# A hybrid mLSTM / HGRN2 decoder layer on eight cores: the launch loads in another order, and x tile n-3 squared in step n of the output projection

## The chip, the cores and the metric

One Trainium2 chip, eight of its cores, one launch. Every core runs the same program on its own share: one prompt sequence of 2048 tokens and 16 of the 128 sample sequences with 8 tokens each. Nothing is exchanged between cores. The metric is the device time of the slowest core in microseconds (us).

## The reference, cut to what matters

For the prompt tokens and the sample tokens the layer computes

```
xn   = rmsnorm(x, g_norm)
proj = xn @ w_in                      # 1024 -> 7 x 1024
xm, zm, om, fh, qh, ih, zh = split(proj)
hm   = mLSTM group: conv(xm), silu, q/k/v, gates, chunkwise recurrence,
       layernorm, * sigmoid(om), + skip, * silu(zm)
oh   = HGRN2 group: recurrence with f = lb + (1 - lb) sigmoid(fh),
       rmsnorm, * silu(zh)
y    = rmsnorm(x + concat(hm, oh) @ w_out, g_final)
```

Both recurrences also return their final states. `rmsnorm` divides a row of 1024 by the root of its mean square. For the change two such norms matter: the first one, on x ahead of `w_in`, and the last one, on y.

## The kernel before

A core works in two passes, p = 0 and p = 1. Pass 0 takes the first eight tiles of 128 prompt tokens, pass 1 the other eight and the tile of sample tokens. A pass has three stages: `hgrn(p)` (projections f, q, v, z, x and the HGRN2 recurrence), `mlstm(p)` and `out_proj(p)`. The program of every engine is written out by hand, one function per engine, and engines meet only by semaphores and at the end of each stage (`stage_end`, `stage_arrive`). In each engine's queue the order is the order of the code.

x tiles go through a chain of their own, called norm here, once for each tile i of pass p:

- SP loads the tile (128 x 1024, f32, 512 KB) into a ring of six buffers `xtH` for pass 0 (L2123) and of three buffers `xtO` for pass 1 (L2195, L2201). A buffer is loaded anew after VectorE has read it (`v_norm`, "xsb").
- ScalarE squares it and sums the squares (`norm`, L905 to L909) into `ss1`.
- GpSimd makes the root of the mean (`roots_x`, L1874 and L1877) into `rs1`.
- VectorE scales the tile to bf16 (`norm_in`, L1340).
- TensorE transposes it in eight pieces (L448).
- VectorE multiplies by the norm's weight and writes it to `xnT` (`norm_out`, L1345).

At launch GpSimd issues the first weight load `load_w(0, 0)` (its f and q blocks), makes its constants (`const`, L1891 to L1914), then takes the roots of tiles 0 to 7, with further weight loads behind tiles 2, 4, 6 and 7. A weight load carries two blocks of 128 columns: 1 MB of f32 is read and written as 512 KB of bf16. SP issues x tiles 0 to 5, then ten small loads (the vectors in `small_loads` and the gate bias twice), then x tiles 6 and 7. VectorE's `const2` (from L1318) needs the small loads; it stands behind the norms of all eight tiles. ScalarE's `const` and then its first tanh (L1059) follow from it. TensorE goes: transposes of tiles 0 to 3, f projection of unit 0 (L680, eight matmuls), transposes of tiles 4 to 7, f of unit 1, q of both units, then the v tokens (L726), whose first output takes the PSUM bank of f's unit 0.

In `out_proj(0)` the steps are n = 8 hf + i, with hf the half of the 1024 output columns and i the tile. In step n TensorE makes y (16 matmuls, L665), VectorE adds x to it (L1836), ScalarE squares the sum (L1285) and, in the second half, makes the root of the final norm (L1289, L1292), for which VectorE adds the two halves' sums (L1846); VectorE scales the tile one step later (L1856) and SP stores it. The norms of pass 1's nine x tiles are laid between: ScalarE squares x tile n-4 in steps 4 to 12, ahead of the square of y; VectorE scales tile n-4 in the same steps, ahead of the add; TensorE transposes tile n-5 behind y; VectorE writes tile n-5 to `xnT` behind the add.

```
                        if p == 0 and 4 <= n < 13:
                            norm_in(1, n - 4)
                        if hf == 0:
                            e.wait_ge(*d_yx[i].at(p))
                        e.wait_ge(*p_fin.at(p, i, hf))
```

These are VectorE's lines (L1831 to L1835); the change leaves them as they are.

Of the kernel before, what the change touches and what calls it, by code (L numbers as in the profile page):

```python
# [71 lines left out]
def build_program(table):  # L72
# [42 lines left out]
    with ExitStack() as st:  # L115
# [3 lines left out]
        def sig(name, step=1):  # L119
            return Sig(nc, st, name, table, step)  # L120
# [167 lines left out]
        a_norm, v_norm, p_norm, g_norm = sig("a_norm"), sig("v_norm"), sig("p_norm"), sig("g_norm")  # L288
# [21 lines left out]
        def tiles(p):  # L310
            return 8 if p == 0 else 9
# [49 lines left out]
        def w_last(p, kind, n):  # L361

            last = len(units(p)) - 1
            if kind in "fqz":
                return p_chain.at(p, n, kind, last)
            if kind == "x":
                return p_xm.at(p, n, last)
            if kind == "v":
                return p_vtok.at(p, n // 4, tiles(p) - 1)
            if kind == "m":  # L370
                return p_proj.at(p, n, "kT", last) if n > 0 else p_proj.at(p, 0, "k", tiles(p) - 1)
            return p_zo.at(p, (n // 2) * len(units(p)) + last, n % 2, kind[0])
# [522 lines left out]
        def scalar_program(e):  # L895
# [9 lines left out]
            def norm(p, i):  # L905
                e.wait_ge(*d_x[i % XT[p]].at(p, i))
                if i > 0:
                    e.wait_ge(*a_norm.at(p, i - 1))
                e.activation(out=junk[p][:], in_=xt[p][i % XT[p]][:], func=AF.Square, accum_out=ss1[:, i:i + 1]).then_inc(*a_norm.up(p, i))  # L909
# [365 lines left out]
            def out_proj(p):  # L1275
                for hf in range(2):
                    for i in range(tiles(p)):
                        if hf + i > 0:
                            e.wait_ge(*(a_fin.at(p, i - 1, hf) if i > 0 else a_fin.at(p, tiles(p) - 1, 0)))
                        n = 8 * hf + i  # L1280
                        if p == 0 and 4 <= n < 13:
                            norm(1, n - 4)
                            e.wait_ge(*a_norm.at(1, n - 4))
                        e.wait_ge(*v_fin.at(p, i, hf))
                        e.activation(out=junk4[:, 0:512], in_=Y[:, i, hf * 512:(hf + 1) * 512], func=AF.Square, accum_out=ss4[:, hf, i:i + 1]  # L1285
                                     ).then_inc(*a_fin.up(p, i, hf))
                        if hf == 1:
                            e.wait_ge(*v_fin.at(p, i, "ss"))
                            e.activation(out=ss4[:, 0, i:i + 1], in_=ss4[:, 0, i:i + 1], func=AF.Ln, scale=1.0 / 1024.0, bias=epsc[:, 0:1]  # L1289
                                         ).then_inc(*a_fin.up(p, i, "ln"))  # L1290
                            e.wait_ge(*a_fin.at(p, i, "ln"))
                            e.activation(out=ss4[:, 0, i:i + 1], in_=ss4[:, 0, i:i + 1], func=AF.Exp, scale=-0.5).then_inc(*a_fin.up(p, i, "rs"))  # L1292

            for p in range(2):
                hgrn(p)
                stage_end(e, END["hgrn%d" % p])
                mlstm(p)
                stage_end(e, END["mlstm%d" % p])
                out_proj(p)
                stage_end(e, END["fin%d" % p])  # L1300
# [569 lines left out]
        def gpsimd_program(e):  # L1870
            def roots_x(p, i):

                e.wait_ge(*a_norm.at(p, i))
                e.tensor_scalar(out=rs1[:, i:i + 1], in0=ss1[:, i:i + 1], scalar1=1.0 / 1024.0, scalar2=EPS, op0=ALU.mult, op1=ALU.add  # L1874
                                ).then_inc(*g_norm.up(p, i, "ms"))
                e.wait_ge(*g_norm.at(p, i, "ms"))
                e.tensor_tensor(out=rs1[:, i:i + 1], in0=rs1[:, i:i + 1], in1=mhalf[:, 0:1], op=ALU.pow).then_inc(*g_norm.up(p, i))  # L1877

            def load_w(p, j):

                if j > 29:
                    p, j = p + 1, j - 30
                if p == 2:
                    return
                for r in range(2 * j, 2 * j + 2):
                    if 30 * p + j >= 5:
                        e.wait_ge(*(w_last(p, *wseq[r - 10]) if r >= 10 else w_last(p - 1, *wseq[r + 50])))
                e.dma_start(out=wr[:, 2 * j % 10:2 * j % 10 + 2].rearrange("p b k n -> p (b k n)"),  # L1888
                            in_=w_seq_d[:, 2 * j:2 * j + 2, :].rearrange("p b n -> p (b n)")).then_inc(*d_w[j % 5].up(30 * p + j))
# [209 lines left out]
                        elif d == 3:  # L2099
                            skips(p, hh, u)  # L2100

            load_w(0, 0)
            const()
            for i in range(8):
                roots_x(0, i)
                if i in (2, 4, 6, 7):
                    load_w(0, {2: 1, 4: 2, 6: 3, 7: 4}[i])
            for p in range(2):
# [10 lines left out]
        def sync_program(e):  # L2119
            for i in range(8):  # L2120
                if i > 5:
                    e.wait_ge(*v_norm.at(0, i - 6, "xsb"))
                e.dma_start(out=xtH[i % 6][:], in_=x_d[i]).then_inc(*d_x[i % 6].up(0, i))  # L2123
                if i == 0:
                    e.dma_start(out=gcol[:], in_=gcol_d).then_inc(*d_gcol.up())
                if i == 5:
                    for a, b in small_loads:
                        e.dma_start(out=a[:], in_=b).then_inc(*d_const.up())
                    e.dma_start(out=bg[:], in_=bg_d).then_inc(*d_const.up())
                    e.dma_start(out=bgf[32:36, :], in_=bg_d).then_inc(*d_const.up())  # L2130
# [88 lines left out]
        with nc.Block() as block:  # L2219
            block.tensor(tensor_program)  # L2220
            block.scalar(scalar_program)
            block.vector(vector_program)
            block.gpsimd(gpsimd_program)
            block.sync(sync_program)
# [80 lines left out]
```

## Time and profile before

| | |
|---|---|
| runs shown | 1127.97 and 1108.66 us, median 1118.31 |
| profiled execution | 1111.7 us |
| its span on the slowest core (core 3) | 1110.1 us |
| spans of the eight cores | 1094.5 to 1110.1 us |
| TensorE matmul busy | 914.9 us, 82% of the span |
| VectorE, ScalarE, GpSimd busy | 58%, 49%, 34% |
| chain that ended last, by engine | PE 54%, DVE 17%, issue 13%, ACT 6%, DMA 4%, POOL 3% |

The profile shows one execution on its slowest core, in us from the start of the span. PE is TensorE, DVE is VectorE, ACT is ScalarE, POOL is GpSimd, SP is the engine that issues most loads and stores; a q behind a name is its sequencer. L680 is line 680 of the kernel before. q1 is the DMA queue that SP feeds, q0 the one that GpSimd feeds. "Chain" means the chain of waits: from the last instruction back, at each step to what released it.

### The profile page before, as it was taken

Reading aid. Unit: us, or ns where it says so; the run is one execution under the profiler, and the core shown is the slowest. Engines: PE = TensorE matmul, PEld = TensorE weight load, DVE = VectorE, ACT = ScalarE, POOL = GpSimd, SP = SyncE. Lnnn points to the kernel's source line nnn. Section 1 sums busy time; section 2 is a strip of 40 time slices with the busy share of each in tenths; the row PEclk is TensorE's granted clock in tenths of the full one; section 3 lists DMA queues with packets and bytes.
Section 4 is the critical chain, followed back from the end, with each engine's and each line's share of the span. In section 5 each row is a group of like instructions: output and inputs, shape, how many; then the busy total and the mean of one; then the engine's idle time right before and its main releaser. Section 6 shows DMA issues by size and latency. Waiting matters only on the chain.

```text
span 1110.1 us, 22205 instructions; the slowest of 8 cores (1094.5 to 1110.1 us)
## 1 busy us (share of the span) xinstructions
PE 914.9 (82%) x5358; PEld 493.5 (44%) x5358; DVE 642.6 (58%) x1444; ACT 538.9 (49%) x1078; POOL 373.0 (34%) x456
## 2 busy tenths in 40 slices
PE   3899888887778886978998988888785678787797
PEld 2346444443344442434454555455453444444343
DVE  4333555655256676456246676666754577887535
ACT  3453555555365452345456655566444454353133
POOL 5012322222223455210113443433440365555500
PEclk9898999998889997999989989999887899898899
DMA  9291222322129325634335335544340865432654
GB/s 213 39 190 20 39 40 39 43 41 33 20 31 163 56 39 125 201 119 152 58 61 114 63 77 115 117 99 92 73 101 18 172 139 116 136 98 99 136 176 169
DMA packets 78806, 106.35 MB, mean 96 GB/s; under 512 B 4731, under 2 KB 63739, under 8 KB 78558
## 3 DMA queue, kind: packets, MB, share of 16 engines
q0 software_dynamic: 16960, 39.85, 24.4%
q1 hardware_dynamic: 61726, 65.08, 18.7%
q8 instruction: 53, 0.87, 0.3%
q14 instruction: 67, 0.55, 0.2%
HBM read 117.78 MB, written 26.98 MB: 130 GB/s over the span
## 4 chain that ended last, share of the span: by engine, by line
PE 54%; DVE 17%; issue 13%; ACT 6%; DMA 4%; POOL 3%; DVEq 2%; POOLq 0%; ACTq 0%; SPq 0%
PE bank L680 22%; PE bank L665 6%; PE bank L726 5%; PE bank L775 3%; DMA s_wr<-w_seq 2%; PE bank L712 2%; DVE s_AC L1623 2%; PE bank L756 2%; PE bank L757 1%; PE bank L476 1%; DVE s_t1t L1503 1%; DVE s_SG L1680 1%; PE bank L743 1%; DMA s_xtH<-x 1%; ACT s_junk L909 1%
## 5 line engine op out<-in xcount | busy, mean ns | idle before, releaser
L680 PE MATMUL bank<-s_xnT,s_wr 128*128 128x384 bf16 (+1 forms) x1920 | 420.7, 369 | 32.4 <-ACT s_v L965 9.6
L680 PEld LDWEIGHTS bank<-s_xnT,s_wr 128*128 128x128 bf16 x1920 | 185.8, 103 | 198.3 <-issue 78.0
L1680 DVE SCALAR_TENSOR_TENSOR s_SG<-s_SG,s_Rt,bank 128x128 f32<-128x128 f32 x128 | 44.2, 345 | 153.3 <-PE bank L757 107.3
L1144 ACT ACTIVATE s_Stt<-s_SG,s_Rt 128x128 f32<-128x128 f32 x120 | 47.7, 397 | 158.5 <-DVE s_SG L1680 156.5
L1935 POOL TENSOR_TENSOR s_SQ<-s_Oh 128x384 bf16<-128x384 f32 (+1 forms) x40 | 38.7, 968 | 158.1 <-ACT s_Oh L1156 148.7
L775 PE MATMUL bank<-s_Stt,s_QMf 128*128 128x128 f32 x240 | 57.0, 321 | 29.0 <-ACT s_Stt L1144 28.8
L1888 POOL DMA_DIRECT2D s_wr<-w_seq x60 | 35.4, 590 | 120.3 <-PE bank L680 65.8
L1946 POOL TENSOR_TENSOR s_On<-s_Oh,s_ssh 128x384 bf16<-128x384 f32 (+1 forms) x40 | 39.7, 1005 | 107.2 <-ACT s_ssh L1169 87.2
L1285 ACT ACTIVATE s_junk<-s_Y 128x512 bf16<-128x512 f32 x34 | 21.4, 630 | 90.0 <-DVE s_Y L1836 45.1
L1926 POOL TENSOR_TENSOR s_QMf<-s_QS,s_A 128x512 f32<-128x512 bf16 (+2 forms) x40 | 43.8, 1104 | 55.2 <-ACT s_Rt L1099 49.6
L991 ACT ACTIVATE s_Cd<-s_CF,s_DECb 128x257 bf16<-128x257 f32 x60 | 30.8, 513 | 61.6 <-DVE s_CF L1451 56.5
L726 PE MATMUL bank<-s_wr,s_xnT 128*128 128x512 bf16 x272 | 59.0, 379 | 0.0
L775 PEld LDWEIGHTS bank<-s_Stt,s_QMf 128*128 128x128 f32 x240 | 38.4, 202 | 45.1 <-issue 39.9
L2050 POOL TENSOR_TENSOR s_XA<-s_t1t,s_zb 128x768 bf16<-128x768 f32 (+1 forms) x20 | 37.1, 1854 | 51.1 <-DVE s_t1t L1508 41.1
L1623 DVE TENSOR_TENSOR_SCAN s_AC<-s_msk,s_A 128x384 f32<-128x384 bf16 (+1 forms) x40 | 39.9, 1048 | 24.0 <-ACT s_A L1086 23.9
L1669 DVE TENSOR_TENSOR s_ATsb<-bank,s_cmask 128x128 bf16<-128x128 f32 x128 | 36.1, 282 | 23.7 <-PE bank L757 22.9
L1451 DVE SCALAR_TENSOR_TENSOR s_CF<-s_CF,s_DECb,bank 128x257 f32<-128x257 f32 x64 | 30.7, 480 | 28.6 <-PE bank L540 27.0
L771 PE MATMUL bank<-s_vtok,s_ATsb 128*128 128x128 bf16 x128 | 28.8, 225 | 21.8 <-DVE s_ATsb L1669 21.6
L1649 DVE SCALAR_TENSOR_TENSOR s_KM<-s_A,s_AC 128x384 bf16<-128x384 f32 (+1 forms) x40 | 27.9, 712 | 22.4 <-ACT s_AC L1106 22.4
L726 PEld LDWEIGHTS bank<-s_wr,s_xnT 128*128 128x128 bf16 x272 | 26.6, 98 | 32.0
L2041 POOL TENSOR_SCALAR s_hn<-s_numh,s_w 128x256 bf16<-128x256 f32 x68 | 37.5, 561 | 4.7 <-POOL s_w L2029 4.7
L712 PE MATMUL bank<-s_XA,s_dg 128*128 128x512 bf16 (+2 forms) x160 | 37.1, 357 | 1.1 <-ACT s_ZS L1075 1.0
(271 smaller groups left out, 1929.0 us busy)
## 6 DMA issues: line engine op xcount, KB each, us to landing
s_wr<-w_seq POOLq DMA_DIRECT2D x60, 512.0 KB, 6.3
s_Y<-x SPq DMA_DIRECT2D x17, 512.0 KB, 7.6
y<-s_Y SPq DMA_DIRECT2D x17, 512.0 KB, 2.7
s_Sst<-sS SPq DMA_DIRECT2D x16, 512.0 KB, 5.0
sSo<-s_Sst SPq DMA_DIRECT2D x16, 512.0 KB, 4.0
s_Cst<-sC SPq DMA_DIRECT2D x16, 512.0 KB, 4.0
sCo<-s_Cst SPq DMA_DIRECT2D x16, 512.0 KB, 3.1
s_xtO<-x SPq DMA_DIRECT2D x9, 512.0 KB, 4.2
```

The costliest lines, as they stand in the source:

```text
L665: m = e.matmul(banks[b][:, :], lhsT=src_[:, kc % 8, i * 128:(i + 1) * 128], rhs=wo[:, (kc + 8) % 16, :], start=kc == 0, stop=kc == 15)
L680: m = e.matmul(banks[b][:, 0:n], lhsT=wr[:, slot, k, :], rhs=xnT[:, k, c0:c0 + n], start=k == 0, stop=k == 7)
L712: m = e.matmul(banks[b][:, 0:n], lhsT=dg[kc % 2][:, j, :], rhs=XA[:, kc, c0 + j + 1:c0 + j + 1 + n], start=j == 0, stop=j == 3)
L726: m = e.matmul(banks[b][:, :], lhsT=xnT[:, k, i * 128:(i + 1) * 128], rhs=wr[:, s0_:s0_ + 4, k, :], start=k == 0, stop=k == 7)
L775: m = e.matmul(banks[bo][:, oc], lhsT=QMf[h % 2][:, cs], rhs=Stt[i % 2][:], start=False, stop=True)
L1144: e.activation(func=AF.Copy, out=Stt[i % 2][:], in_=SG[:, h, :], scale=Rt[h % 2][:, i:i + 1]).then_inc(*a_tile.up(p, h, i, "St"))
L1623: e.tensor_tensor_scan(out=AC[:, c0:c0 + n], data0=msk64[:, c0:c0 + n], data1=A3[:, c0:c0 + n], initial=0.0, op0=ALU.mult, op1=ALU.add).th ...
L1680: e.scalar_tensor_tensor(out=SG[:, h, :], in0=SG[:, h, :], scalar=Rt[h % 2][:, i:i + 1], in1=banks[ringU.of("u", p, h, i)][:, 0:128], op0= ...
L1926: e.tensor_tensor(out=QMf[h % 2][:, c0:c0 + n], in0=QS[:, c0:c0 + n], in1=A3[:, c0:c0 + n], op=ALU.mult).then_inc(*g_chain.up(p, h, "QMf", u))
L1935: e.tensor_tensor(out=SQ[:, 0:t1 - t0, :], in0=Oh[:, o:o + t1 - t0, :], in1=Oh[:, o:o + t1 - t0, :], op=ALU.mult).then_inc(*g_post.up(p, h ...
L1946: e.tensor_tensor(out=On[u % 2][:, 0:t1 - t0, :], in0=Oh[:, o:o + t1 - t0, :], in1=ssh[:, h % 2, t0:t1].unsqueeze(2).to_broadcast([128, t1 ...
L2041: e.tensor_scalar(out=hn[k % 2][:, j, :], in0=numh[:, num_slot(p, k, j), 0:256], scalar1=w4[:, k % 2, 4, j:j + 1], scalar2=w4[:, k % 2, 3, ...
```

## The change

Three edits. GpSimd's first weight load moves from ahead of the constants to behind the roots of x tile 0. SP's small loads move from behind x tile 5 to behind x tile 7. In `out_proj(0)` ScalarE squares x tile n-3 in steps 3 to 11, where it squared tile n-4 in steps 4 to 12.

```diff
@@ scalar_program, out_proj
                         n = 8 * hf + i
-                        if p == 0 and 4 <= n < 13:
-                            norm(1, n - 4)
-                            e.wait_ge(*a_norm.at(1, n - 4))
+                        if p == 0 and 3 <= n < 12:
+                            norm(1, n - 3)
+                            e.wait_ge(*a_norm.at(1, n - 3))
                         e.wait_ge(*v_fin.at(p, i, hf))
@@ gpsimd_program
-            load_w(0, 0)
             const()
             for i in range(8):
                 roots_x(0, i)
+                if i == 0:
+                    load_w(0, 0)
                 if i in (2, 4, 6, 7):
                     load_w(0, {2: 1, 4: 2, 6: 3, 7: 4}[i])
@@ sync_program
                 if i == 0:
                     e.dma_start(out=gcol[:], in_=gcol_d).then_inc(*d_gcol.up())
-                if i == 5:
+                if i == 7:
                     for a, b in small_loads:
```

On ScalarE, at the start of `out_proj(0)`, L1285 is the square of a half of y and L909 the square of an x tile of pass 1 (L991 and L1002 end the stage ahead):

```order
 L991 ACTIVATE s_Cd<-s_CF,s_DECb 128x257
 L1002 ACTIVATE s_numh<-bank 128x257
-L1285 ACTIVATE s_junk,s_ss<-s_Y 128x512 x4
+L1285 ACTIVATE s_junk,s_ss<-s_Y 128x512 x3
 L909 ACTIVATE s_junk,s_ss<-s_xtO 128x1024
 L1285 ACTIVATE s_junk,s_ss<-s_Y 128x512
```

The first x tile now follows three squares of y instead of four, and so does each later one by one step.

In SP's queue at launch, in the kernel before (`xtH` is a buffer of the x tiles, the others are the small loads):

```order
L2123 DMA s_xtH<-x 128x1024
L2125 DMA s_gcol<-gcol 128x8
L2123 DMA s_xtH<-x 128x1024 x5
L2128 DMA s_cwcol<-cwcol 128x32
L2128 DMA s_cbcol<-cbcol 128x8
L2128 DMA s_mlncol<-mlncol 128x8
```

and in the kernel after:

```order
L2124 DMA s_xtH<-x 128x1024
L2126 DMA s_gcol<-gcol 128x8
L2124 DMA s_xtH<-x 128x1024 x7
L2129 DMA s_cwcol<-cwcol 128x32
L2129 DMA s_cbcol<-cbcol 128x8
L2129 DMA s_mlncol<-mlncol 128x8
```

Seven x tiles instead of five stand between the norm's weight and the first small load. The last two of them wait for VectorE to free their buffers, and the small loads are queued behind that wait.

In GpSimd's queue at launch (`wr` holds the weights, `rs` is the root of an x tile):

```order
 L1874 TENSOR_SCALAR s_rs<-s_ss 128x1
 L1877 TENSOR_TENSOR s_rs<-s_rs,s_mhalf 128x1
+L1888 DMA s_wr<-w_seq 128x2048
 L1874 TENSOR_SCALAR s_rs<-s_ss 128x1
 L1877 TENSOR_TENSOR s_rs<-s_rs,s_mhalf 128x1
```

The load that was ahead of all constants now stands between the roots of tile 0 and of tile 1.

## Rows read from the trace of the kernel before

**Rows 1.** Chain of waits, 0 to 80 us: start us, us, what.
```profile
1.96 0.42 SPq L2123
2.43 10.86 DMA s_xtH<-x
...
40.38 27.63 PE bank L726 x128
```

**Rows 2.** Timeline of the launch: start us, us, instructions, idle time before and releaser.
```profile
1.57 0.78 POOL L1888 DMA_DIRECT2D s_wr<-w_seq  x1 [0.88 <-POOLq L73]
...
8.44 0.58 POOL L1877 TENSOR_TENSOR s_rs<-s_rs,s_mhalf 128x1 f32<-128x1 f32 x1
...
12.10 1.06 ACT L909 ACTIVATE s_junkH<-s_xtH 128x1024 bf16<-128x1024 f32 x1 [4.18 <-DMA s_xtH<-x]
...
14.41 0.75 DVE L1340 TENSOR_SCALAR s_xsbH<-s_xtH,s_rs 128x1024 bf16<-128x1024 f32 x1 [4.53 <-POOL s_rs L1877]
...
21.95 3.57 PE L680 MATMUL bank<-s_xnT,s_wr 128*128 128x512 bf16 x8 [1.91 <-DVE s_xnT L1345]
...
32.64 0.15 DVE L1318 TENSOR_TENSOR s_lbc<-s_lbp 128x8 f32<-128x8 f32 x1
...
37.41 1.08 ACT L1059 ACTIVATE s_A<-bank 128x512 f32<-128x512 f32 x2
```

**Rows 3.** DMA queues (packets, MB, share): 6 to 8, 12 to 14, 32 to 34 us.
```profile
q0 software_dynamic: 43, 0.18, 62.8%
q1 hardware_dynamic: 47, 0.19, 38.9%
...
q1 hardware_dynamic: 189, 0.69, 98.3%
...
q0 software_dynamic: 73, 0.24, 63.5%
```

**Rows 4.** The weight tile wr, 0 to 60 us.
```profile
DMA to landing us min/median/max: 8.4/10.0/15.4
```

**Rows 5.** Chain of waits in the output projection of pass 0.
```profile
465.57 0.69 DVE s_Y L1836
...
467.28 1.16 ACT s_junk L909 x2
...
470.32 0.69 DVE s_Y L1836
```

**Rows 6.** TensorE's timeline in the output projection of pass 0.
```profile
461.44 0.61 PE L448 MATMUL bank<-s_identb,s_xsbO 128*128 128x128 bf16 x8 [0.37 <-issue]
461.88 1.89 PE L665 MATMUL bank<-s_woA,s_mixB 128*128 128x512 bf16 x8
463.61 1.89 PE L665 MATMUL bank<-s_woA,s_XA 128*128 128x512 bf16 x8
...
510.43 1.89 PE L665 MATMUL bank<-s_woB,s_XA 128*128 128x512 bf16 x8
```

**Rows 7.** VectorE's timeline in the output projection of pass 0.
```profile
460.89 0.68 DVE L1836 TENSOR_TENSOR s_Y<-bank,s_Y 128x512 f32<-128x512 f32 x1
...
503.07 0.75 DVE L1340 TENSOR_SCALAR s_xsbO<-s_xtO,s_rs 128x1024 bf16<-128x1024 f32 x1 [1.85 <-POOL s_rs L1877]
...
506.73 0.68 DVE L1836 TENSOR_TENSOR s_Y<-bank,s_Y 128x512 f32<-128x512 f32 x1
```

**Rows 8.** The tile buffers xtO: count, ns min/median/max, first and last start.
```profile
L2201 SPq DMA_DIRECT2D s_xtO<-x x6: 327/328/328, 461.0 to 486.8; - x6
...
DMA to landing us min/median/max: 2.9/3.9/9.6
```

**Rows 9.** DMA of the whole core, 17 to 18 us.
```profile
DMA packets 566, 0.26 MB, mean 262 GB/s; under 512 B 512, under 2 KB 512, under 8 KB 566
```

**Rows 10.** DMA queues, 63.0 to 63.5 us.
```profile
q0 software_dynamic: 17, 0.07, 74.6%
q1 hardware_dynamic: 63, 0.03, 25.9%
```

## The prediction

> **What bounds the kernel now.** I read the table of times first: the profiled execution took 1111.7 us and its slowest core's span is 1110.1, so 1.6 us lie outside the span. Then the page's slices and its chain by line: TensorE is busy 82% of the span, and what keeps it from more is many short waits; no single line holds the time. The change touches two stretches, the first 40 us and the output projection of the first pass (some 60 us from 454 us), so I read each by its own chain and timeline.
>
> At launch the chain is one transfer, 10.86 us of waiting for an x tile, then short pieces on ScalarE, GpSimd and VectorE; from 40.38 us TensorE runs without a break [rows 1]. In the timeline ScalarE comes to x tile 1 only at 12.10 us, after 4.18 us of idle time, although its load was issued at 1.96 [rows 1, 2]. The first weight load, w0, was issued just before, at 1.57. The queue shares say why: from 6 to 8 us the weights' queue q0 takes 62.8% of the DMA time and the x tiles' queue q1 38.9%, at nearly equal packet counts (43 and 47). From 12 to 14 q1 has the engines alone and moves 0.69 MB [rows 3]. So one weight block in front holds the x tiles up by some 5 us.
>
> In the output projection of pass 0 the chain goes round the engines in every step: VectorE adds y of step n, ScalarE squares it, then squares x tile n-3, GpSimd makes its root, VectorE scales that tile and only then adds y of step n+1. From 465.57 to 470.32 this ring takes 4.75 us [rows 5]. TensorE needs less: its transposes start at 461.44, the two halves of y at 461.88 and 463.61, so 0.44 + 2 x 1.73 = 3.90 us a step, and then it waits for VectorE's scaled tile [rows 6]. Later steps, with two small ScalarE operations more, are longer: nine steps from 460.89 to 506.73, 5.09 on average [rows 7].
>
> **The projection, term by term.** No instruction is added or removed. ScalarE's square of tile n-3 now stands ahead of the square of y(n), where tile n-4 stood; VectorE still scales tile n-4 in step n. So a whole step lies between square and scaling, and the ring is opened: the same chain may now take two steps, 2.5 us for each. The next limits are TensorE with 3.90 and VectorE, whose own work in the fullest kind of step is 503.07 to 506.73, 3.66 us [rows 7]. TensorE is left as the bound.
>
> From its transposes at 461.44 it has ten groups of transposes (0.44 each, the group of the convolution rows taken as one of them) and ten y tiles (3.45 each): 4.4 + 34.5 = 38.9, end at 500.3. Before, the last half starts at 510.43 and takes 1.89, end at 512.3 [rows 6]. The ceiling is a gain of 12.0 us.
>
> What is late next is x. SP refills a tile buffer after VectorE has scaled the tile three before. The first refill is issued at 461.0, behind seven other loads of 512 KB; landing takes 2.9 us at least, 3.9 at the median, 9.6 at most [rows 8]. ScalarE now wants that tile right after the square of y(5), at about 465. With 9.6 us it is there at 470.7, it is scaled about 2.8 us later (square, roots, scaling), at 473.5, and TensorE, which without waits wants it at 473.1, loses 0.4. From then on a refill is issued about 2 us after the add of some step and lands 3.9 later; ScalarE comes for it two steps and 0.8 = 8.6 us after that add. So refills are hidden as long as one takes under 6.6 us. For the first of them, and for VectorE lying only 0.24 us a step below TensorE, I take off 1.0: **11.0 us**. The bounds are 5 (every refill at 9.6 us, worked out as rival 2, less 2 for a badly placed table load) and 12.2.
>
> The end of the stage keeps its form: VectorE and ScalarE finish the last tiles, all engines meet, TensorE has done four weight blocks ahead. It only moves earlier. The y stores stand behind the x refills in SP's order as before, and move with them.
>
> **Launch, term by term.** Behind the change q1 runs alone until w0 starts. At 0.69 MB in 2 us an x tile of 0.52 MB takes 1.5 us, so tile 1 is there at about 7 us instead of 12. GpSimd ends the roots of tile 0 at 9.02 as before, issues w0 in 0.78, and does the roots of tile 1 until about 10.7. VectorE scales tile 1 at about 10.8 instead of 14.41 [rows 2]. From there to the first projection at 21.95 the chain is VectorE's own work on four tiles, 7.5 us, and stays. So the projection could start 3.6 us earlier, at 18.3, if w0 is in. A weight load lands 8.4 us after its issue at the least and 10.0 at the median [rows 4]: issued at 9.0 it is there at 17.4 to 19.0. That is just in time, or 0.7 late.
>
> Against it speak the small loads. They now stand behind x tile 7 and its wait on VectorE, and are issued from about 12 to 21 us. So far they pass while q0 is idle: 512 packets under 512 B from 17 to 18 us, about 1000 in all. Beside a busy q0 small packets go far slower: 63 of q1 beside 17 of q0 in the half microsecond from 63.0, some 126 a microsecond [rows 9, 10]. About 1000 of them, following x tile 7 (in at about 21.7), need 8 us or more beside the weights, which run to nearly 34 us [rows 3] since the sum of the bytes is what it was. I put the end of the small loads between 29 and 35.
>
> The Trainium skill (DMA: Bandwidth & Descriptors, Queues, rings and completion order) says that a DMA engine alternates between the queue rows it has work for, a whole packet at a time. The equal counts of [rows 3] agree, for large packets. Taken strictly, one small packet for one weight packet, the last small load would land only after the last weights, at about 35 us, and the launch would gain nothing.
>
> VectorE takes the constants at 32.64, ScalarE's first tanh follows at 37.41 and takes about 0.6 us (two take 1.08, overlapping); it frees the bank for which TensorE comes at 40.38 [rows 1, 2]. From constants to free bank it is 5.4 us, so with the constants at time C TensorE goes on at max(40.4 - 3.6, C + 5.4). C up to 31.4 costs nothing; C = 35.0 eats all of the gain; C = 37 costs 2 us. I take C = 32.5: **2.5 us**, between -2 and 4.5.
>
> **Sum.** 11.0 + 2.5 = 13.5 us from 1111.7: 1098.2, rounded 1098. Behind both places nothing is tied to a fixed moment; the rest is shifted. The two runs shown lie at 1108.66 and 1127.97, and their median of 1118.31 is 0.6% above the profiled execution; I predict on the latter's footing. A measurement of this kernel can tell about 2% from no change, and 1.2% lies inside that.
>
> **Rivals.**
> 1. The small loads swallow the launch. For it: the alternation of the queues. Against it: q0 should have a gap while the last weight load waits for the roots of tile 7. With C at 35 to 37 the gain is 11.0 - 0 to 2, the time 1101 to 1103. Chance 0.27.
> 2. Refills bound the projection. A cycle over three tiles is landing + 3.2 us (square, roots, scaling, issue). At 9.6 us this is 12.8 / 3 = 4.3 a step against 5.09, so nine steps save 7, and with 2.5 at launch the time is 1102, with less there 1105. Against it: the later x loads find q1 nearly empty. Chance 0.10.
> 3. The same mechanism on the slower side: with a landing of over 12.1 us the step is longer than 5.09. At 14 us it is 5.7, nine steps cost 5.6 us, and with nothing gained at launch the time is 1117. ScalarE's wait for x then holds y's own square as well. No x load in [rows 8] is so late. Chance 0.03.
> 4. The ring opens, but TensorE does not follow, since something that the ring concealed (banks, the order of VectorE's small operations) sets 4.7 us a step: nine steps save 3.5, with the launch 6.0, time 1106. Chance 0.05.
> 5. Both places at their ceilings, 1111.7 - 12.2 - 4.5 = 1095, and a steadier TensorE clock behind them, so that the time ends under 1089.5. Chance 0.07.
>
> The forecast itself has 0.48. The range goes from 1089, for rival 5, to 1111, for rivals 2 and 4 and the scatter of the runs. Faster by over 2%: 0.07; within 2%: 0.91; slower by over 2%: 0.02.
>
> **What would show it.** Projection right: the chain of that stretch is mainly TensorE's y lines, VectorE no longer waits for the roots, y steps take 3.9 to 4.2 us, and the last y half ends some 47 us after the stage's meeting instead of 59. Wrong: ScalarE waits for x tiles in steps 6 and later, or steps stay at 4.7. Launch right: ScalarE squares x tile 1 at about 8 us, the first projection starts at about 18.3, the first tanh between 34 and 38. Wrong: the first projection waits for its weights, or TensorE stands ahead of the v tokens while VectorE waits for constants. The whole is wrong if both stretches gain as said and the span does not.

## The result, and the profile after

| | before | after |
|---|---|---|
| median of the runs | 1109.91 us (10 runs) | 1098.17 us (11 runs) |
| ratio, with its 95% interval | | 0.9888 [0.9871, 0.9905] |
| profiled execution | 1111.7 us | 1099.3 us |
| its span on the slowest core | 1110.1 us | 1097.7 us (core 2) |
| spans of the eight cores | 1094.5 to 1110.1 | 1082.6 to 1097.7 |

The changed kernel is faster by 1.12%, some 12.4 us. That is inside the 2% which a measurement of this kernel is taken to tell from no change, but the interval of the ratio does not reach 1. Some executions are disturbed, with one die at a lower granted clock and a longer time; ratios here and below are formed without them, so two medians divided can differ from them a little.

All edits only move work. So two stretches are read again, the output projection and the launch, each with its beginning and its end. One more table is worked out from the timelines: for each core of a profiled execution the start of an instruction, and then the mean over the eight cores. One core is not enough at launch, since the cores differ there by several us.

### The output projection of pass 0

The chain of waits on core 2 of the changed kernel (start us, us, what), to be set against [rows 5]:

```profile
455.07 5.54 DMA s_xtO<-x
...
464.27 0.61 PE bank L448 x8
464.88 3.45 PE bank L665 x16
...
503.71 0.47 issue
```

Where VectorE, ScalarE and GpSimd stood in turn, the chain is now TensorE alone from its first transposes to the end of the stage. The share of L665 in the chain that ended last went from 6% of the span to 9%. This is the changed kernel's line:

```profile
PE bank L680 22%; PE bank L665 9%; PE bank L726 5%; PE bank L775 3%; DMA s_wr<-w_seq 3%; PE bank L712 2%; DMA s_xtH<-x 2%; PE bank L756 2%; DVE s_AC L1623 2%; PE bank L757 1%; PE bank L476 1%; PE bank L743 1%; DVE s_SG L1680 1%; DVE s_t1t L1503 1%; POOL s_SQ L1935 1%
```

TensorE's timeline in the same stretch, against [rows 6]:

```profile
464.27 0.61 PE L448 MATMUL bank<-s_identb,s_xsbO 128*128 128x128 bf16 x8 [1.67 <-DVE s_xsbO L1340]
464.71 1.89 PE L665 MATMUL bank<-s_woA,s_mixB 128*128 128x512 bf16 x8
466.44 1.89 PE L665 MATMUL bank<-s_woA,s_XA 128*128 128x512 bf16 x8
468.17 0.61 PE L448 MATMUL bank<-s_identb,s_xsbO 128*128 128x128 bf16 x8
...
501.82 1.89 PE L665 MATMUL bank<-s_woB,s_XA 128*128 128x512 bf16 x8
504.18 5.36 PE L680 MATMUL bank<-s_xnT,s_wr 128*128 128x384 bf16 x32 [0.47 <-issue]
```

From one group of transposes to the next it is 468.17 - 464.27 = 3.90 us. From the first transposes to the end of the last y half it is 501.82 + 1.89 - 464.27 = 39.4 us, where the prediction counted 38.9.

ScalarE does wait for x tiles, at the squares of the first four of them (3.08, 0.78, 2.19 and 2.37 us, in steps 3 to 6). The last two of these rows, and the line on the landing of the tile buffers xtO, to be set against [rows 8]:

```profile
467.70 1.06 ACT L909 ACTIVATE s_junk<-s_xtO 128x1024 bf16<-128x1024 f32 x1 [2.19 <-DMA s_xtO<-x]
...
472.09 1.06 ACT L909 ACTIVATE s_junk<-s_xtO 128x1024 bf16<-128x1024 f32 x1 [2.37 <-DMA s_xtO<-x]
```

```profile
DMA to landing us min/median/max: 2.9/5.0/9.5
```

Landing has become slower at the median (5.0 us against 3.9), and VectorE still waits for the roots that follow those squares. The question is whether TensorE feels it. The view of VectorE's scaling line L1340 in this stretch answers that, in the changed kernel:

```profile
its engine sat idle before it (us, times) until:
  POOL s_rs L1877: 11.7, 4
who waited for it (us, times):
  PE bank L448: 1.7, 1
```

and in the kernel before:

```profile
its engine sat idle before it (us, times) until:
  POOL s_rs L1877: 25.5, 9
who waited for it (us, times):
  PE bank L448: 8.3, 7
```

VectorE waited nine times and now waits four times; TensorE waited for it seven times and now waits once, at the stage's start. The other waits are on engines with time to spare. Measured over all cores from SP's first load of an xtO tile (right behind the engines' meeting) to the first projection of the next stage (L680), the stretch has shrunk from 59.7 us on average (59.2 to 60.8) to 48.3 (47.7 to 49.1): 11.4 us. All of it lies behind the first transposes. They start 8.4 us after that load in both kernels, on the mean of the cores; from there to the end of the last y half it was 50.9 us and is 39.4.

### The launch

The chain on core 2, 0 to 80 us, against [rows 1]:

```profile
1.06 3.97 DMA s_xtH<-x
...
11.53 13.70 DMA s_xtH<-x
...
38.59 27.64 PE bank L726 x128
```

One long wait for an x tile has been replaced by another. It was tile 2, squared at 13.42 right behind tile 1 (10.86 us in the chain); it is now tile 7, the last one, with 13.70. The timeline, against [rows 2]:

```profile
7.64 1.06 ACT L909 ACTIVATE s_junkH<-s_xtH 128x1024 bf16<-128x1024 f32 x1
8.59 1.02 POOL L1888 DMA_DIRECT2D s_wr<-w_seq  x1
10.70 0.76 DVE L1340 TENSOR_SCALAR s_xsbH<-s_xtH,s_rs 128x1024 bf16<-128x1024 f32 x1 [1.21 <-POOL s_rs L1877]
19.39 3.57 PE L680 MATMUL bank<-s_xnT,s_wr 128*128 128x512 bf16 x8 [3.08 <-DMA s_wr<-w_seq]
25.37 1.06 ACT L909 ACTIVATE s_junkH<-s_xtH 128x1024 bf16<-128x1024 f32 x1 [3.88 <-DMA s_xtH<-x]
31.14 0.17 DVE L1318 TENSOR_TENSOR s_lbc<-s_lbp 128x8 f32<-128x8 f32 x1
31.75 6.83 PE L680 MATMUL bank<-s_xnT,s_wr 128*128 128x512 bf16 x23 [1.86 <-DVE s_xnT L1345]
```

Tile 1 is squared at 7.64 instead of 12.10 and scaled at 10.70 instead of 14.41; the first projection starts at 19.39 instead of 21.95 (and waits for w0). But tile 7 is squared only at 25.37. The queues on this core, first 16 to 18 us, then 26 to 28 (packets, MB, share):

```profile
q0 software_dynamic: 55, 0.20, 69.8%
q1 hardware_dynamic: 60, 0.24, 33.5%
...
q0 software_dynamic: 72, 0.24, 70.5%
q1 hardware_dynamic: 853, 0.06, 29.3%
```

At 16 to 18 us x packets take turns with weight packets, as they did before the change at 6 to 8 us [rows 3]. The small loads pass mostly in the 2 us from 26 (853 of their some 1000 packets), 746 of them from 26 to 27, where q0 has only 52.0%. This core's constants start at 31.14, with nothing to wait for in them.

Core 5 of the same execution shows the other outcome. There tile 7 came earlier, VectorE stood ahead of its constants, and TensorE ahead of the v tokens:

```profile
33.94 0.17 DVE L1318 TENSOR_TENSOR s_lbc<-s_lbp 128x8 f32<-128x8 f32 x1 [3.83 <-DMA s_bgf<-bg]
```

```profile
39.46 3.13 PE L726 MATMUL bank<-s_wr,s_xnT 128*128 128x512 bf16 x9 [2.24 <-ACT s_A L1059]
```

The constants at 33.94 and 5.4 us make 39.3, and TensorE goes on at 39.46.

Between f of unit 1 and the v tokens TensorE has 24 matmuls without a break, and they don't take the same time on every core. This is TensorE on core 2 and on core 0 (window, length, busy and matmuls recorded in it, granted clock as a share of full speed, DMA share, GB/s):

```profile
31.75:38.40 6.65, 6.65 (x23) 0.74 0.25 42
30.80:38.90 8.10, 8.10 (x25) 0.63 0.29 58
```

On both, the granted clock is the lower of its two levels (0.50) at first and the full one later: it rises between 35 and 36 us on core 2 and between 36 and 37 us on core 0. So core 0 had f of unit 1 a microsecond earlier and the v tokens half a microsecond later.

Over all eight cores, the mean starts in us (f0 and f1 are the f projections of units 0 and 1; "waited" counts the cores whose VectorE stood for the last small load; v is the first matmul of the v tokens, behind which no engine sees the launch any more; "stage" is the stretch of the output projection measured above). The rows of the experiments stand here too:

| kernel | f0 | tile 7 squared | f1 | waited | v | stage |
|---|---|---|---|---|---|---|
| before | 22.3 | 23.9 | 33.1 | 0 | 40.3 | 59.7 |
| after | 19.7 | 25.6 | 31.6 | 2 | 39.2 | 48.3 |
| g0, after once more | 19.5 | 25.9 | 31.9 | 4 | 39.4 | 48.4 |
| e1, projection only | 22.5 | 25.1 | 33.0 | 0 | 40.1 | 48.4 |
| e2, launch only | 20.1 | 27.0 | 33.1 | 1 | 40.0 | 59.9 |
| e3, w0 only | 19.4 | 29.5 | 36.4 | 0 | 43.7 | 59.9 |
| e4, small loads only | 22.5 | 22.3 | 33.2 | 6 | 41.3 | 59.8 |
| f1, x tile n-2 | 20.0 | 26.9 | 32.9 | 2 | 40.2 | 48.6 |
| f2, first x tiles earlier | 20.1 | 27.0 | 33.0 | 1 | 40.6 | 48.2 |
| f3, weights late | 19.9 | 26.0 | 32.1 | 0 | 39.2 | 48.7 |
| f4, f2 and f3 | 19.8 | 25.4 | 31.5 | 0 | 38.7 | 48.7 |
| g1, weights late, small loads last | 19.6 | 22.2 | 30.4 | 5 | 39.4 | 48.3 |
| g2, small loads by ScalarE, weights late | 21.0 | 24.5 | 31.7 | 0 | 38.7 | 48.3 |
| g3, small loads by ScalarE | 20.8 | 27.5 | 33.6 | 0 | 40.7 | 48.6 |

Between v and the engines' meeting ahead of the output projection lie 412.1 us before and 412.8 after, so nothing large is lost or gained on the way. But from one execution to another this mean goes from 409.4 (e4) to 414.8 (e3), which is more than the launch edits move.

### The profile page after: what moved, and what is told of

It is laid out like the page before. It is cut to its first block, busy times and chain, and to the rows that moved or that the text cites. A ratio compares the mean times of both kernels' runs of the same rounds, so it can differ in the third digit from the quotient of the medians.

```text
span 1097.7 us, 22152 instructions; the slowest of 8 cores (1082.6 to 1097.7 us)
## 1 busy us (share of the span) xinstructions
PE 905.7 (83%) x5305; PEld 493.0 (45%) x5358; DVE 643.0 (59%) x1444; ACT 538.4 (49%) x1078; POOL 374.9 (34%) x456
## 4 chain that ended last, share of the span: by engine, by line
PE 57%; DVE 15%; issue 12%; DMA 5%; ACT 5%; POOL 3%; DVEq 2%; POOLq 0%; ACTq 0%; SPq 0%
PE bank L680 22%; PE bank L665 9%; PE bank L726 5%; PE bank L775 3%; DMA s_wr<-w_seq 3%; PE bank L712 2%; DMA s_xtH<-x 2%; PE bank L756 2%; DVE s_AC L1623 2%; PE bank L757 1%; PE bank L476 1%; PE bank L743 1%; DVE s_SG L1680 1%; DVE s_t1t L1503 1%; POOL s_SQ L1935 1%
## 5 line engine op out<-in xcount | busy, mean ns | idle before, releaser
L680 PE MATMUL bank<-s_xnT,s_wr 128*128 128x384 bf16 (+1 forms) x1889 | 413.9, 367 | 36.2 <-ACT s_v L965 10.1
L680 PEld LDWEIGHTS bank<-s_xnT,s_wr 128*128 128x128 bf16 x1920 | 185.6, 102 | 199.5 <-issue 79.0
L1935 POOL TENSOR_TENSOR s_SQ<-s_Oh 128x384 bf16<-128x384 f32 (+1 forms) x40 | 39.2, 981 | 156.6 <-ACT s_Oh L1156 147.6
L991 ACT ACTIVATE s_Cd<-s_CF,s_DECb 128x257 bf16<-128x257 f32 x60 | 30.8, 513 | 60.3 <-DVE s_CF L1451 55.3
L1285 ACT ACTIVATE s_junk<-s_Y 128x512 bf16<-128x512 f32 x34 | 21.4, 630 | 73.0 <-POOLq L318 43.5
L1623 DVE TENSOR_TENSOR_SCAN s_AC<-s_msk,s_A 128x384 f32<-128x384 bf16 (+1 forms) x40 | 39.9, 1048 | 23.6 <-ACT s_A L1086 23.6
L1669 DVE TENSOR_TENSOR s_ATsb<-bank,s_cmask 128x128 bf16<-128x128 f32 x128 | 36.2, 283 | 24.6 <-PE bank L757 23.9
L771 PE MATMUL bank<-s_vtok,s_ATsb 128*128 128x128 bf16 x128 | 28.6, 224 | 19.9 <-DVE s_ATsb L1669 19.8
L977 ACT ACTIVATE s_zb<-bank 128x384 bf16<-128x384 f32 (+1 forms) x40 | 21.3, 532 | 35.9 <-PE bank L680 26.3
```

What stands on the lines that cost most here:

```text
L680: m = e.matmul(banks[b][:, 0:n], lhsT=wr[:, slot, k, :], rhs=xnT[:, k, c0:c0 + n], start=k == 0, stop=k == 7)
L1623: e.tensor_tensor_scan(out=AC[:, c0:c0 + n], data0=msk64[:, c0:c0 + n], data1=A3[:, c0:c0 + n], initial=0.0, op0=ALU.mult, op1=ALU.add).th ...
L1935: e.tensor_tensor(out=SQ[:, 0:t1 - t0, :], in0=Oh[:, o:o + t1 - t0, :], in1=Oh[:, o:o + t1 - t0, :], op=ALU.mult).then_inc(*g_post.up(p, h ...
```

## The experiments

Every kernel computes the whole layer. They ran in three groups; the kernel before had medians of 1114.53, 1112.8 and 1113.07 us beside them. The first group takes the change apart, the second looks for what limits each of the two places now, the third tests a second theory of the launch.

### First group: the change taken apart

**e1, the projection edit alone**, on the kernel before:

```diff
-                        if p == 0 and 4 <= n < 13:
-                            norm(1, n - 4)
-                            e.wait_ge(*a_norm.at(1, n - 4))
+                        if p == 0 and 3 <= n < 12:
+                            norm(1, n - 3)
+                            e.wait_ge(*a_norm.at(1, n - 3))
```

> The kernel before with the projection edit alone. Theory A (two terms that add, the projection the large one): steps of y at 3.90 us from TensorE, ratio 0.990 to 0.992, some 9 to 11 us faster. Rival B (the launch gives more than half of what was gained, or the projection's gain is given back behind the stage): ratio above 0.994, though the steps are at 3.9.

Measured: 1100.3 us, ratio 0.9886 [0.9865, 0.9907], that is 12.7 us of 1114.53 less. The stage took 48.4 us. TensorE's timeline has the step of the changed kernel, 476.15 - 472.25 = 3.90 us:

```profile
472.25 0.61 PE L448 MATMUL bank<-s_identb,s_xsbO 128*128 128x128 bf16 x8
...
476.15 0.61 PE L448 MATMUL bank<-s_identb,s_xsbO 128*128 128x128 bf16 x8
```

This edit alone gives as much as the whole change, within what can be told apart. Expected were 9 to 11 us.

**e2, the two launch edits alone:**

```diff
-            load_w(0, 0)
             const()
             for i in range(8):
                 roots_x(0, i)
+                if i == 0:
+                    load_w(0, 0)
...
-                if i == 5:
+                if i == 7:
                     for a, b in small_loads:
```

> The kernel before with both launch edits and not the projection's. Theory A: v tokens 1 to 2 us earlier on most cores, ratio 0.997 to 1.000, so 0 to 3 us faster. Rival B: ratio 0.993 or lower. In the trace the first f projection should wait for its weights at about 19.4 us, f of unit 1 for x tile 7 at about 25, and on one or two cores VectorE should wait for the last small load.

Measured: 1114.49 us, ratio 0.9983 [0.9966, 1.0], so 1.9 us less with an interval of about 1.9 on either side. The v tokens start at 40.0 on average, against 40.3 before, where 1 to 2 us had been expected; tile 7 came at 27.0 instead of about 25.

**e3, only w0 moved** (the first part of that diff):

> The kernel before with only the first weight load moved behind the roots of x tile 0; the small loads stay behind x tile 5. If the small loads' new place is what costs the launch its gain (theory S), this one gains more than both edits: v tokens at 37 or earlier, ratio 0.996 or lower, and no core waits for constants. If x tile 7 is the bound (theory X), tiles 6 and 7 are issued later here (14 us and on, behind the small loads), land later than 25 us, and the v tokens start no earlier than with both edits, at 39 to 40 us; ratio 0.999 to 1.001.

Measured: 1118.31 us, ratio 1.0032 [1.0017, 1.0046], slower by 3.6 us. The v tokens start at 43.7, 3.4 us late. That is theory X's direction, but beyond the 39 to 40 us it allowed. The small loads stand ahead of tiles 6 and 7 here, and w0 runs beside them. SP's queue on core 4 shows that the two last x loads took 4.01 us to issue, the second alone 3.03:

```profile
10.37 4.01 SPq L2124 DMA_DIRECT2D s_xtH<-x  x2
```

and in the chain of that core the wait for tile 6, the first of these two, is the longest piece of the launch:

```profile
10.37 18.40 DMA s_xtH<-x
```

**e4, only the small loads moved** (the second part):

> The kernel before with only the small loads moved behind x tile 7; the first weight load stays in front. Both theories: x tile 1 still lands at about 12 us, so the first f projection stays at about 22; tiles 6 and 7 come some 2 us earlier but were not waited for. v tokens at 40 us, ratio 0.999 to 1.002. If the small loads can be late by themselves, constants wait for a small load on some cores and those v tokens start after 41 us.

Measured: 1112.39 us, ratio 0.999 [0.9974, 1.0005], no difference. Tile 7 is early (22.3), but on six cores the constants are late. Core 0:

```profile
37.11 0.17 DVE L1318 TENSOR_TENSOR s_lbc<-s_lbp 128x8 f32<-128x8 f32 x1 [3.92 <-DMA s_bgf<-bg]
```

```profile
42.61 3.61 PE L726 MATMUL bank<-s_wr,s_xnT 128*128 128x512 bf16 x16 [1.49 <-ACT s_A L1059]
```

37.11 and the 5.4 us from constants to free bank make 42.5, as measured (42.61). What follows from e3 and e4: the launch edits are not two gains that add up. Each, alone, makes the v tokens later, by 3.4 and by 1.0 us, and together they leave them about where they were.

### Second group: what limits the two places now

**f1, one step further ahead:** the changed kernel, but ScalarE squares x tile n-2 in step n.

```diff
-                        if p == 0 and 3 <= n < 12:
-                            norm(1, n - 3)
-                            e.wait_ge(*a_norm.at(1, n - 3))
+                        if p == 0 and 2 <= n < 11:
+                            norm(1, n - 2)
+                            e.wait_ge(*a_norm.at(1, n - 2))
```

> The changed kernel with x tile n-2 squared in step n, one step further ahead. If TensorE is now the bound of the projection (theory P), nothing is left to gain: steps of y stay at 3.90, the stage stays at 47.7 to 49.1 us from its meeting to the next f projection, ratio 0.987 to 0.990. If ScalarE's ring still held a part (rival R), the stage is over 1 us shorter. If ScalarE's wait for x in early steps hurts, it is longer by 1 us or more.

Measured: 1100.37 us, ratio 0.9886 [0.9861, 0.9911]; stage 48.6 against 48.3. Starting earlier still gives nothing, as it must be if TensorE's own 3.90 us set the step.

**f2, the first x tiles ahead of y's:** one wait of TensorE is left in the changed kernel, 1.67 us ahead of its first transposes, for a tile whose load shares the queue with y's rows.

```diff
                 stage_end(e, END["mlstm%d" % p])
+                if p == 0:
+                    for i in range(3):
+                        e.dma_start(out=xtO[i][:], in_=x_d[x_row(1, i)]).then_inc(*d_x[i].up(1, i))
                 for i in range(5, tiles(p)):
-                    if p == 0:
-                        e.dma_start(out=xtO[i - 5][:], in_=x_d[x_row(1, i - 5)]).then_inc(*d_x[i - 5].up(1, i - 5))
```

> The changed kernel with SP loading x tiles 0 to 2 of pass 1 ahead of the three last tiles of y's own x. In the changed kernel TensorE waited 1.67 us ahead of its first transposes (464.27), for a tile that landed 5.54 us after the stage's meeting. Theory P: TensorE is the bound in all steps but this one, so the wait shrinks to under 0.8 us and the stage by 0.5 to 1.5 us, ratio 0.987 to 0.989. Rival: the add of tile 5 now waits for its x instead, and the stage is the same.

Measured: 1101.68 us, ratio 0.9906 [0.9879, 0.9934]; stage 48.2. Nothing gained, where 0.5 to 1.5 us of the stage had been expected. The wait itself hardly moved: on the mean of the cores it is 0.77 us, against 0.87 in the changed kernel and 0.85 in the kernel before. The tile that TensorE waits for, x tile 0, stood first behind the meeting already, and the edit only moves tiles 1 and 2 and y's rows behind it. So f2 does not show what taking this wait away would give.

**f3, weights late:** in the changed kernel w0 stays behind the roots of tile 0, weight loads 1 to 4 go behind the roots of tiles 4, 5, 6, 7, and the small loads go back behind tile 5. The theory (X) was that tile 7 is late only because three weight loads run beside it.

```diff
-                if i in (2, 4, 6, 7):
-                    load_w(0, {2: 1, 4: 2, 6: 3, 7: 4}[i])
+                if i in (4, 5, 6, 7):
+                    load_w(0, {4: 1, 5: 2, 6: 3, 7: 4}[i])
...
-                if i == 7:
+                if i == 5:
```

> The changed kernel with the small loads back behind x tile 5 and the second to fifth weight load behind the roots of tiles 4, 5, 6 and 7 instead of 2, 4, 6 and 7. Theory X (the launch is bound by x tile 7, which shares the DMA engines with the weights): tile 7 lands at 20 to 22 us instead of 25, f of unit 1 starts at about 30 us, the v tokens at 36.5 to 38, ratio 0.985 to 0.988. Theory S (the late place of the small loads was the main cost): v tokens no earlier than in the changed kernel on cores that did not wait for constants, so 38 to 39; then the rise is from the small loads alone. If the weights become late, TensorE waits for them at the v tokens.

Measured: 1099.34 us, ratio 0.988 [0.9851, 0.991]. X in this form fell: tile 7 was squared at 26.0 on average, not at 20 to 22. On core 2, ScalarE waited for it:

```profile
26.28 1.06 ACT L909 ACTIVATE s_junkH<-s_xtH 128x1024 bf16<-128x1024 f32 x1 [2.85 <-DMA s_xtH<-x]
```

and the queues of 14 to 16 us say what was in front of it, with a single weight load, w0, in flight:

```profile
q0 software_dynamic: 65, 0.27, 90.9%
q1 hardware_dynamic: 98, 0.04, 10.2%
```

q1 sends 98 packets that hold 0.04 MB together, so nearly all of them are small loads. They get through in turns with packets of the weights, and the x tiles behind them in the same queue wait. The v tokens came at 39.2, as in the changed kernel.

**f4, f2 and f3 together:**

> Both last edits on the changed kernel: weights later and small loads early at launch, x tiles first in the projection. If the parts add, ratio 0.984 to 0.987, so 2 to 4 us faster than the changed kernel.

Measured: 1100.36 us, ratio 0.9875 [0.9846, 0.9905]; stage 48.7, v at 38.7. Its ratio misses the 0.984 to 0.987 that a sum of gains would have given.

### Third group: a second theory of the launch

The theory formed after f3 (Q): whatever shares the DMA engines takes turns packet by packet, whatever its size. A small packet ahead of an x tile costs it a turn as a large one does, and a small packet behind it waits for a turn as long as the weights run. Then tile 7 is early only if neither weights nor small loads run beside or ahead of it, and the constants are early only if the small loads get their turns before the weights begin. The changed kernel ran once more beside these as the measure.

**g0, the changed kernel once more:**

> The changed kernel itself, as the measure for the three beside it. Ratio 0.988 to 0.990. v tokens at 38.5 to 41 us, so on the mean of the cores within 1 us of the kernel before.

Measured: 1097.58 us, ratio 0.9862 [0.9834, 0.989], a little under the 0.988 expected. The interval overlaps that of the result, 0.9888 [0.9871, 0.9905].

**g1, weights late** with the small loads left behind tile 7 (f3's first edit alone):

> The changed kernel (small loads behind x tile 7) with the second to fifth weight load behind the roots of tiles 4 to 7. Theory Q (x tiles 6 and 7 are late because whatever shares the engines with them, weights or small loads, takes its turn packet by packet): only the first weight load runs beside tiles 6 and 7 now, so tile 7 is there at 19 to 22 us and f of unit 1 starts at 29.5 to 31. The small loads then run beside the later weights, so several cores should wait for constants (VectorE waiting for the last small load until 32 to 36 us), and the v tokens start at 37.5 to 40; ratio 0.985 to 0.989. If tile 7 still comes after 24 us, theory Q is wrong.

Measured: 1099.88 us, ratio 0.9879 [0.9851, 0.9907]. Tile 7 at 22.2 and f1 at 30.4, the earliest of all kernels, which speaks for Q. The price came at the constants, on five cores. Core 7, the worst:

```profile
35.53 0.17 DVE L1318 TENSOR_TENSOR s_lbc<-s_lbp 128x8 f32<-128x8 f32 x1 [6.14 <-DMA s_bgf<-bg]
```

```profile
41.05 3.57 PE L726 MATMUL bank<-s_wr,s_xnT 128*128 128x512 bf16 x8 [4.56 <-ACT s_A L1059]
```

Its queues from 22 to 24 us, while the small loads pass beside the weights:

```profile
q0 software_dynamic: 84, 0.30, 97.6%
q1 hardware_dynamic: 168, 0.03, 10.1%
```

Two small packets for one of q0 are 84 a microsecond; alone they ran at 512 in one [rows 9].

**g2, g1 with the small loads issued by ScalarE at its very start,** in a queue of their own:

```diff
                 if p == 0:
+                    for a, b in small_loads:
+                        e.dma_start(out=a[:], in_=b).then_inc(*d_const.up())
+                    e.dma_start(out=bg[:], in_=bg_d).then_inc(*d_const.up())
+                    e.dma_start(out=bgf[32:36, :], in_=bg_d).then_inc(*d_const.up())
                     for i in range(8):
                         norm(0, i)
```

> As the one before, but ScalarE issues the ten small loads at the very start, when it only waits for x tile 0. Theory Q: they pass before the first weight load begins, cost the x tiles some 1 to 2 us in front, and nobody waits for constants. Tile 7 at 20 to 23 us, f of unit 1 at 29.5 to 31, v tokens at 36.5 to 38.5 on every core, ratio 0.984 to 0.987, the fastest of all. Rival: the small packets hold x tile 0 or 1 up by more than 3 us, and the launch is no earlier than now.

Measured: 1096.78 us, ratio 0.985 [0.982, 0.9879]. No core waited for constants, and v starts at 38.7. But tile 7 came at 24.5, where 20 to 23 was expected. Two things were paid for: ScalarE's issues delay its first square to 8.52 (core 4),

```profile
8.52 1.06 ACT L909 ACTIVATE s_junkH<-s_xtH 128x1024 bf16<-128x1024 f32 x1
```

and the small packets (q10) now take turns with the x tiles (q1). Core 4, 6 to 8 us, then 10 to 12 (from 8 to 10 they are 157 to 166):

```profile
q1 hardware_dynamic: 95, 0.36, 78.0%
q10 hardware_dynamic: 95, 0.00, 2.6%
...
q1 hardware_dynamic: 156, 0.57, 88.1%
q10 hardware_dynamic: 156, 0.01, 4.6%
```

**g3, the small loads by ScalarE alone** (weights at 0, 2, 4, 6, 7 as in the changed kernel):

> The changed kernel with the small loads issued by ScalarE at the very start and the weights in their places (behind the roots of tiles 0, 2, 4, 6, 7). Theory Q: no core waits for constants, but tile 7 still runs beside the second and third weight load, so it lands at 24 to 26 us and the v tokens start at 38.5 to 39.5; ratio 0.986 to 0.989, between the changed kernel and the one with late weights.

Measured: 1099.39 us, ratio 0.9874 [0.9848, 0.9901]. Tile 7 at 27.5 (24 to 26 expected), v at 40.7, about where the kernel before has it. With the weights not held back, taking the small loads out of q1 does not bring tile 7 forward. Here Q has even the direction wrong: it put tile 7 and the v tokens no later than in the changed kernel (25.6 and 39.2, in g0 25.9 and 39.4), and both came later. In g2 it had the direction right and tile 7 too early. A part of this may be ScalarE's late start: tile 1 is squared at 9.6 on average in g3 and at 9.5 in g2, against 8.1 in the changed kernel.

g2 is the lowest of all, but its interval overlaps that of g0 of the same group (0.9862 [0.9834, 0.989]). No version is shown to beat the changed kernel.

## Why the prediction was right, and where it was not

The time was forecast at 1098 us and came out at 1098.17. The sum was better than its terms, so they are taken one by one.

**The footing: good, with 1.8 us of error.** The forecast was made against the 1111.7 us of the profiled execution rather than the median of the two runs shown, 1118.31. The median of ten runs is 1109.91.

**Projection, 11.0 us: right in mechanism and size.** The stage is 11.4 us shorter over eight cores, and e1 alone 12.7 by its ratio, with about 2 either way. The ring over four engines is gone from the chain, TensorE's 3.90 us a step is exact, and f1, which starts the squares a step earlier still, gives nothing more. So rival 2 (the loads as the bound) and rival 4 (4.7 us a step) are out. The 1.0 us taken off went to another account than the one named. On core 2 the late refills cost TensorE nothing, since all nine steps took 3.90. Its stretch is 39.4 us against 38.9 for small ends that the count left out: the group of the convolution rows takes 0.63 us instead of 0.44, the last half its full 1.89 instead of 1.73, and nine steps 35.2 instead of 35.0.

Two signs given in advance misled. "ScalarE waits for x tiles in steps 6 and later" was to mean that this part is wrong, and ScalarE did wait in step 6, 2.37 us for the first refilled buffer. And VectorE was no longer to wait for the roots, but did so four times, 11.7 us in all, behind ScalarE's waits. Neither cost TensorE anything, because a whole step lies between the scaling and its use. A wait on an engine is no sign that the bound is there. The last y half ended 48.6 us after the meeting on core 2 and 47.9 on the mean, where some 47 were foretold.

**Launch, 2.5 us: mis-sized.** Its first half was right: tile 1 squared at 7.64 (about 8 foretold), and VectorE through with the first four tiles at 18.35 (18.3 foretold). Two terms behind it were not.

- The landing of w0 was put at 8.4 to 10.0 us behind its issue. It took 10.7 on core 2 and 10.6 to 11.3 on all cores; in the kernel before, w0 itself had taken 10.2 on the core shown. So the first projection waited for its weights on all eight cores, which had been named as a sign of being wrong, and on core 2 it came at 19.39, 1.0 us behind VectorE. Its gain on the mean is 2.6 us instead of 3.6.
- The step that failed is the clause "x tile 7 (in at about 21.7)". It was squared at 25.6 on average. The working gave w0 a price only for what it delays at the front, tiles 0 to 5, and took the rest as "the chain is VectorE's own work ... and stays". But w0 now runs later, and with w1 and w2 it falls on tiles 6 and 7, whose packets alternate with theirs. So tile 7, at 23.9 in the kernel before and at 25.1 in e1, which has the same launch, has not come earlier at all, and the gain in front of it runs into this wait. Of the 2.6 us won at f0, 1.5 are left at f1.

The constants were not the term that was wrong. VectorE came to them at 32.0 on the mean of the cores, with 32.5 assumed. At v 1.1 us of the gain are left in the profiled execution; late constants take some of it on core 5, and TensorE's clock in the matmuls between f1 and v moves it by more than a microsecond from core to core. Over five profiled executions with the launch edits (after, g0, e2, f1, f2) the v tokens start at 39.9 on average, over two without (before, e1) at 40.2. That is 0.3 us where 2.5 were foretold, and as the five go from 39.2 to 40.6, it can't be told from nothing. e2 measured 1.9 with 1.9 either way, which holds both nothing and all of it.

**Rival 1, the small loads swallow the launch: half of it occurred.** On two and on four cores of the changed kernel's two profiled executions VectorE stood for the last small load. On three of these six the formula max(40.4 - 3.6, C + 5.4) gives the start of the v tokens within 0.2 us (core 5 of after among them), and so it does on all six such cores of e4 and all five of g1. On the other three, core 0 of after among them, v came 0.9 to 1.1 us later than the formula, behind the projections. On the cores without this wait the small loads passed in a gap of the weights, as the argument against this rival said, and tile 7 was late instead. The formula lacked two terms: v could also not start before tile 7 was through, nor before the matmuls in front of it at the clock that they got.

**Strict alternation.** The Trainium skill (DMA: Bandwidth & Descriptors, Queues, rings and completion order) has a DMA engine alternate between the queue rows it has work for, by whole packets. The prediction read this as one of the profile's packets for one, and then set it aside for C = 32.5. The trace agrees closely between two hardware queues: in g2, 95 small packets against 95, 157 against 166, 156 against 156. It does not agree between small packets and the weights' queue, where there were 98 to 65 and 168 to 84. Read strictly, the launch was to gain nothing, and by the mean of the v tokens it gained 0.3 us. What the reading had not been applied to was tile 7, where it mattered as well.

**Why the total hit.** In part by luck. The gain was put at 13.5 us, and it is 11.7 between the two medians and 12.4 by the ratio. The footing was 1.8 us too high, and that makes up for it. Within the gain the launch gave less than said and the projection, by the stage or by e1, 0.4 to 1.7 us more. All of these errors are within the scatter: cores of one execution differ by 15 us in their spans, far more than the launch edits give.

**What stays open.** What the launch edits add to the projection edit in device time is not resolved: e1's ratio is 0.9886, the changed kernel's 0.9888 and 0.9862. Also not settled is why tile 7 came later in g2 and g3 than by counting turns, how much of that is ScalarE's late start, and why small packets get more than every other turn beside the weights.

## What to carry to other kernels

Where a chain of waits goes round three or four engines in each step of a loop, look for one producer whose input is ready a step sooner. Moving it a step ahead here turned 5.09 us a step (4.75 in the first half) into TensorE's 3.90 without an instruction more or less, and a second step ahead gave nothing. Moving a load out of the way of one transfer puts it beside another: follow it to its new neighbours, packet by packet, before counting a gain. Small loads are no exception, since beside busy queues they are priced by packets, not by bytes. Take the edits of a bundle apart, because here one carried the gain and one of the others alone was a loss.

## What the runs showed of the hardware that was not expected

Small packets and large ones from two hardware queues took nearly equal turns: in g2, 95 packets of q1 (0.36 MB) against 95 small ones, 166 against 157, and 156 (0.57 MB) against 156. Against the weights' queue the small ones got more than that, 98 to 65 in f3 and 168 to 84 in g1, still far below their pace alone (512 in a microsecond [rows 9]).

The issue of a load can take long in itself: SP needed 4.01 us for the two x loads of e3's row, which stand behind ten small loads, 3.03 of them for the second, where a refill of xtO took 0.33 [rows 8]. Why was not tried.

The same matmuls at launch, some 24 without a break, took 6.65 us on one core and 8.10 on another of the same execution, at granted clocks of 0.74 and 0.63 over that stretch.
